# The second key norm of a pair, moved on GpSimd from behind the block solving into its twelfth step

## Chip, cores and metric

One core of one Trainium2 chip runs the whole program. The metric is the device time in microseconds of one execution; each time given for a kernel is the median of several.

## What is computed

A backbone block over 256 latent tokens with 256 context tokens, width 1024, in single precision. After a modulated RMS norm, one projection feeds two token mixers. The one that matters here is a gated delta rule over 8 heads, forward and backward:

```python
q, k, v = jnp.split(silu(centred_conv(qkv, conv_w)), 3, axis=-1)
q = l2norm(heads(q)) * (B_HEAD_DIM ** -0.5)
k = l2norm(heads(k))
...
m = jnp.where(strict, einsum('bhnik,bhnjk->bhnij', k_beta, k) * decay, 0.0)
t_inv = triangular_solve(eye + m, eye, left_side=True, lower=True, unit_diagonal=True)
u_val = t_inv @ (v * beta)
w_key = t_inv @ (k_beta * jnp.exp(gc)[..., None])
```

`l2norm` divides by the root of the sum of squares of a head's 128 channels, per token. The triangular inverse `t_inv` is needed per head, direction and chunk before the state recurrence can run. Behind the mixers come the merging projections, the residual, and a grouped mixture of experts with 16 experts, top 2.

## The kernel before, in words

Every engine has its own instruction stream, written out by hand; the streams meet in counting semaphores. The 8 heads are worked on as 4 pairs. The loop `for i in range(PAIRS - 1)` stands in each stream and overlaps two pairs: pair i is at its triangular inverse and its state recurrence, while pair j = i + 1 is projected, convolved and normalised. A "pair 0, 1 or 2" in this text is a turn i of that loop. A last stretch, i = 3, has no next pair beside it. The expert part follows, from about 568 us on.

**The norms.** For pair j there are four: keys of head 0 and of head 1 (`key` 0 and 1; 512 tokens in 4 tiles), queries of head 0 and of head 1 (2 and 3; 256 tokens). ScalarE sums squares out of PSUM (`squares`, L1207 to L1217) and raises `ksq_ready`; GpSimd adds a guard (L899) and takes the power -1/2 (L900) in `key_norm(n)` (L896 to L901), which first waits for `ksq_ready` and at its end raises `knorm_ready`; VectorE multiplies (`normed`, L1810 to L1818, at L1816) and raises `k_normed`; TensorE transposes the result (`turn_back`, L2583, the transposes at L2416).

**The inverse.** The scores of pair i are written to memory, and the 16 x 16 blocks on the diagonals come back, one block in each partition, 128 at a time. GpSimd inverts them in `solve_blocks()` (L921 to L941): 15 steps k = 0 to 14 of a product (L938) and a subtraction (L940), then a copy that turns them (L941) and raises `blocks_solved`. Each instruction of a step waits for the one ahead of it. `key_norm(0)` is called inside, ahead of step k = 4, for i < 3; at i = 3 another small norm is called ahead of k = 8. SP waits for `blocks_solved` in `move_solved` (L670) and stores the solved blocks in four DMAs, then issues two loads of weight halves, and in `move_inverse` (L676) waits for the four stores and issues four loads into `u_half` and four into `t_half`. TensorE merges the blocks to 32, 64 and 128 wide: `level_p(0)` (L2614; it waits for the first four loads, and for `k_normed`), `level_up(0)` (it waits for the other four), `level_p(1)`, `level_up(1)`, `last_p`, `last_up`, with VectorE's masks and updates between (L1849, L1858), and then the four steps of the state.

**The orders around the change.** GpSimd, a turn of the loop (L962 to L973): an output norm, `step_inputs(0)`, `step_inputs(1)`, `solve_blocks()`, `key_norm(1)`, `key_norm(2)`, `key_norm(3)`, `step_inputs(2)`, `step_inputs(3)`. VectorE (L2032 to L2046): `normed(0, 0)`, the taps of channel group 2, the subtraction of a weight half (L1699), its silu (L1806), the subtraction of another half, `normed(1, 1)`, `taps(3)`, `silu(3)`, `taps(4)`, a half, `silu(4)`, `masks(0)`. TensorE (L2902 to L2915): `turn_back(0, 0)`, transposes of group 2, half a chunk of modulation products, `turn_back(1, 1)`, `channels(4)`, transposes of group 3, `channels(5, 0)`, the other half chunk, `channels(5, 1)`, the fold of the chunk (one product in two records, which waits for a copy by ScalarE), `level_p(0)`, transposes of group 4, `level_up(0)`. SP's queue is in order too, so what stands behind `move_solved` in it, the weight halves included, is issued after it.

Of the kernel before, what the change touches and what calls it, by code (L numbers as in the profile page):

```python
# [28 lines left out]
PAIRS = HEADS // 2  # L29
# [64 lines left out]
def block_kernel(nc, x, c, ctx, c_ctx, w_ada, b_ada, norm1_g, norm2_g, w_in, a_ln_g, a_w_s, a_b_s,  # L94
# [3 lines left out]
    with stack:  # L98
# [164 lines left out]
        def lane_part(n):  # L263
            return lane[:, n * 512:(n + 1) * 512]
# [27 lines left out]
        def square(t):  # L292
            return t.rearrange("p (r c) -> p r c", r=BLOCK)
# [264 lines left out]
        def four(t):  # L558
            return t[:, :].rearrange("p (c n) -> p c n", c=4)

        SPLIT_UNITS = [n for n, (_, q, _) in enumerate(STREAM) if WIDTH[q] == WIDE]
        SPLIT_TOTAL = len(SPLIT_UNITS)
        WIDE_BEFORE = [WIDTH[:q].count(WIDE) for q in range(EXPERTS + 1)]
# [288 lines left out]
        def _(pool):  # L852
# [43 lines left out]
            def key_norm(n):  # L896
                pool.wait_ge(s["ksq_ready"], j * 4 + (n + 1))
                tiles = TILES if n < 2 else 2
                own.after(pool.tensor_tensor(key_lin[:, n, 0:tiles], key_sq[:, n, 0:tiles], guard[:, 0:tiles], ALU.add))  # L899
                pool.tensor_tensor(key_rs[:, n, 0:tiles], key_lin[:, n, 0:tiles], half_neg[:, 0:tiles], ALU.pow)\  # L900
                    .then_inc(s["knorm_ready"], 1)  # L901

            def step_inputs(pos):
                if pos == 0:
                    pool.wait_ge(s["pair_free"], i + 1)
                    pool.wait_ge(s["k_normed"], i * 4 + 2)
                    pool.wait_ge(s["v_copied"], i * 2 + 2)
                    pool.wait_ge(s["gate_dve"], 6)
                if pos >= 2:
                    pool.wait_ge(s["s_ready"], i * 3 + (pos - 1))  # L910
                for d in range(DIRS):
                    t = chunk_at(pos, d)
                    last = pool.tensor_tensor(v_beta[pos % 2][:, :, d, :], v_nat[i % 2][:, :, t, :],  # L913
                                              gates[:, BETA, t, 2 * i:2 * i + 2, d:d + 1].to_broadcast([P, 2, P]), ALU.mult)
                    if pos < TILES - 1:
                        last = pool.tensor_tensor(k_dec[pos % 2][:, :, d, :], k_nat[i % 2][:, :, t, :],
                                                  gates[:, EXP_REST, t, 2 * i:2 * i + 2, d:d + 1].to_broadcast([P, 2, P]),
                                                  ALU.mult)
                last.then_inc(s["step_ready"], 1)

            def solve_blocks():  # L921

                x, y = square(solved_blocks), square(blocks)
                if i == 0:
                    own.after(pool.memset(lane_part(7), 0.0))
                pool.wait_ge(s["m_ready"], i * TILES + TILES)
                own.after(pool.memset(solved_blocks, 0.0))
                own.after(pool.memset(solved_blocks[:, 0:256:BLOCK + 1], 1.0))
                pool.wait_ge(s["landed_blocks"], 32 * i + 32)
                own.after(pool.tensor_copy(y[64:128], square(raw_blocks)[64:128].rearrange("p r c -> p c r")))  # L930
                for k in range(BLOCK - 1):
                    if k == 4 and i < PAIRS - 1:
                        key_norm(0)
                    if k == 8 and i == PAIRS - 1:
                        v_norm()
                    rows_, cols_ = BLOCK - 1 - k, k + 1
                    product_ = block_product[:, 0:rows_ * cols_].rearrange("p (r c) -> p r c", r=rows_)
                    own.after(pool.tensor_tensor(product_, y[:, k + 1:, k:k + 1].to_broadcast([P, rows_, cols_]),  # L938
                                                 x[:, k:k + 1, 0:k + 1].to_broadcast([P, rows_, cols_]), ALU.mult))
                    own.after(pool.tensor_tensor(x[:, k + 1:, 0:k + 1], x[:, k + 1:, 0:k + 1], product_, ALU.subtract))  # L940
                pool.tensor_copy(square(turned_blocks), x.rearrange("p r c -> p c r")).then_inc(s["blocks_solved"], 1)  # L941

            def o_norm(p):
                pool.wait_ge(s["o_squared"], p + 1)
                own.after(pool.tensor_scalar(o_stat[:, 1, :], o_stat[:, 0, :], 4.0 / P, 4 * EPS, ALU.mult, ALU.add))
                pool.tensor_tensor(o_stat[:, 2, :], o_stat[:, 1, :], half_neg[:, 0:4], ALU.pow).then_inc(s["o_power"], 1)

            def v_norm():
                pool.wait_ge(s["v_moments"], 1)
                own.after(pool.tensor_scalar(ln_rs[:, 0, :], ln_mv[:, :, 1], EPS, None, ALU.add))  # L950
                pool.tensor_tensor(ln_rs[:, 1, :], ln_rs[:, 0, :], half_neg[:, 0:2], ALU.pow).then_inc(s["v_power"], 1)

            i = j = 0
# [8 lines left out]
            for i in range(PAIRS - 1):  # L962
                j = i + 1
                if i:
                    o_norm(i - 1)
                step_inputs(0)
                step_inputs(1)
                solve_blocks()
                key_norm(1)
                key_norm(2)  # L970
                key_norm(3)
                step_inputs(2)
                step_inputs(3)  # L973
            i = PAIRS - 1
            o_norm(PAIRS - 2)
            step_inputs(0)
            step_inputs(1)
            solve_blocks()
            step_inputs(2)
            step_inputs(3)  # L980
# [2240 lines left out]
```

## Time and profile before

| | us |
|---|---|
| median of 3 runs | 894.23 (892.73 to 895.08) |
| the profiled execution itself | 892.19 |
| its span in the profile | 890.5 |
| TensorE products busy | 779.6 (88%), mean granted clock 0.959 |
| VectorE / ScalarE / GpSimd busy | 525.3 / 428.5 / 209.4 |

Busy time is what an engine spent inside instructions; a wait is not in it. The timelines give each instruction's start and length, and in brackets how long its engine had been idle and what released it; "issue" stands there when the profile shows nothing that did. PE is TensorE, DVE VectorE, ACT ScalarE, POOL GpSimd, SPq the DMA issues of SyncE. The view of line 587 gives the time from a DMA's issue to its landing. The three turns follow each other at a distance of about 109 us: the product in `level_p(0)` starts at 145.80, 253.91 and 362.60.

### The profile page before, as it was taken

What the parts mean: (1) busy time and instruction counts of PE and PEld (TensorE: products, weight loads), DVE (VectorE), ACT (ScalarE), POOL (GpSimd) and SP (SyncE); (2) the same over time, 40 slices, a digit from 0 to 9 for tenths busy, and PEclk for the clock granted to TensorE, in tenths of its full rate; (3) what the DMA queues carried; (4) which work ended last, traced back from release to release, by engine and by line L of the source; (5) the groups of instructions that cost most, each with busy time, mean ns of one, the idle gap of its engine ahead of it and who ended that gap; (6) DMA issues with size and microseconds to landing.
All of it is one profiled execution on the core that took longest, in us unless ns stands there. A gap on an engine that the chain in (4) does not pass through costs nothing. (4 is left out here: it accounts for less than half of the span.)

```text
span 890.5 us, 16008 instructions
## 1 busy us (share of the span) xinstructions
PE 779.6 (88%) x6416; PEld 640.8 (72%) x6416; DVE 525.3 (59%) x778; ACT 428.5 (48%) x758; POOL 209.4 (24%) x367
## 2 busy tenths in 40 slices
PE   3998998999989998899769998967999989899980
PEld 1678876899758996699769778856776666577750
DVE  2497576357753586545564447658884265357725
ACT  2575653448434474345832335454664356336531
POOL 3103170103701136112330102011612122212212
PEclk9999999999999999999988999987999999989995
DMA  9968369436693356934866558862799999999954
GB/s 313 298 217 231 106 167 202 126 83 152 153 225 93 94 148 167 233 81 117 272 140 171 160 150 264 330 259 95 294 351 418 419 421 420 419 400 410 420 215 144
DMA packets 182678, 208.80 MB, mean 234 GB/s; under 512 B 50702, under 2 KB 155831, under 8 KB 169673
## 3 DMA queue, kind: packets, MB, share of 16 engines
q1 hardware_dynamic: 180249, 203.54, 70.2%
q0 software_dynamic: 2352, 4.20, 1.3%
q8 instruction: 52, 0.85, 0.4%
q14 instruction: 25, 0.20, 0.1%
HBM read 190.64 MB, written 21.27 MB: 238 GB/s over the span
## 5 line engine op out<-in xcount | busy, mean ns | idle before, releaser
L2413 PE MATMUL bank<-hT,half_hi 128*128 128x256 f32 (+1 forms) x1024 | 227.9, 318 | 4.0 <-ACT z_raw L1243 2.3
L2413 PEld LDWEIGHTS bank<-hT,half_hi 128*128 128x128 f32 x1024 | 166.0, 191 | 18.6 <-issue 2.9
L2413 PE MATMUL bank<-hT,half_lo 128*128 128x256 f32 (+1 forms) x512 | 159.0, 311 | 0.0
L1699 DVE TENSOR_TENSOR half_lo<-half_raw,half_hi 128x1024 fp32r<-128x1024 f32 x88 | 108.7, 1237 | 40.7 <-ACT half_hi L1127 40.3
L2145 DVE TENSOR_TENSOR w_lo<-raw,w_hi 128x2048 fp32r<-128x2048 f32 x36 | 85.4, 2381 | 71.7 <-ACT w_hi L1568 71.7
L2413 PE MATMUL bank<-lane 64*64 64x64 f32 (+2 forms) x2096 | 101.2, 235 | 16.7 <-issue 6.4
L2413 PEld LDWEIGHTS bank<-lane 64*64 64x64 f32 (+2 forms) x2096 | 92.7, 147 | 29.5 <-issue 18.2
L1127 ACT CAST half_hi<-half_raw 128x1024 fp32r<-128x1024 f32 x88 | 91.9, 1047 | 31.8 <-PE bank L2413 20.7
L2413 PEld LDWEIGHTS bank<-hT,half_lo 128*128 128x128 f32 x512 | 97.5, 190 | 5.5
L1568 ACT CAST w_hi<-raw 128x2048 fp32r<-128x2048 f32 x36 | 68.7, 1908 | 42.2 <-DMA raw<-in_w_e_dram 24.8
L1795 DVE SCALAR_TENSOR_TENSOR chan<-bank,conv_col,chan 128x508 f32<-128x508 f32 (+3 forms) x96 | 63.1, 658 | 6.7 <-ACT chan L1196 4.2
L2413 PE MATMUL bank<-w_hi,window 128*128 128x512 f32 x192 | 63.1, 396 | 0.0
L2413 PE MATMUL bank<-w_lo,window 128*128 128x512 f32 x192 | 62.0, 397 | 0.2 <-DVE w_lo L2145 0.2
L913 POOL TENSOR_TENSOR lane<-v_nat,gates 128x256 f32<-128x256 f32 x32 | 25.0, 787 | 122.0 <-DVE lane L1879 100.2
L2413 PE MATMUL bank<-raw,narrow_window 128*64 128x256 f32 x448 | 51.2, 381 | 0.0
L2145 DVE TENSOR_TENSOR w_lo<-raw,w_lo 128x2048 fp32r<-128x2048 f32 x18 | 43.5, 2417 | 5.2 <-ACT w_lo L1568 5.1
L2413 PEld LDWEIGHTS bank<-raw,narrow_window 128*64 128x64 f32 x448 | 31.4, 137 | 18.6 <-issue 3.6
L2413 PEld LDWEIGHTS bank<-w_hi,window 128*128 128x128 f32 x192 | 36.1, 188 | 9.5 <-POOL narrow_window L1032 0.8
L2413 PEld LDWEIGHTS bank<-w_lo,window 128*128 128x128 f32 x192 | 35.6, 189 | 8.3 <-DVE w_lo L2145 0.6
L1568 ACT CAST w_lo<-raw 128x2048 fp32r<-128x2048 f32 x18 | 34.3, 1906 | 11.2 <-PE bank L2413 8.2
L2413 PE MATMUL bank<-w_lo,act_hi 128*128 128x512 f32 x108 | 38.8, 414 | 0.4 <-DVE w_lo L2145 0.4
L899 POOL TENSOR_TENSOR key_lin<-key_sq,guard 128x4 f32<-128x4 f32 (+1 forms) x16 | 5.5, 345 | 121.8 <-ACT sq_junk L1215 121.5
(362 smaller groups left out, 1375.4 us busy)
## 6 DMA issues: line engine op xcount, KB each, us to landing
raw<-in_w_e_dram SPq DMA_DIRECT2D x96, 1024.0 KB, 11.0
half_raw<-in_w_in_dram SPq DMA_DIRECT2D x64, 512.0 KB, 5.0
half_raw<-in_w_ada_dram SPq DMA_DIRECT2D x32, 512.0 KB, 4.7
raw<-in_w_ada_dram SPq DMA_DIRECT2D x8, 1024.0 KB, 11.3
dense<-staged SPq DMA_DIRECT2D x32, 128.0 KB, 4.5
half_raw<-in_w_proj_a_dram SPq DMA_DIRECT2D x8, 512.0 KB, 5.3
half_raw<-in_w_proj_b_dram SPq DMA_DIRECT2D x8, 512.0 KB, 5.0
half_raw<-in_w_out_dram SPq DMA_DIRECT2D x8, 512.0 KB, 7.1
```

The source lines that it names most:

```text
L899: own.after(pool.tensor_tensor(key_lin[:, n, 0:tiles], key_sq[:, n, 0:tiles], guard[:, 0:tiles], ALU.add))
L913: last = pool.tensor_tensor(v_beta[pos % 2][:, :, d, :], v_nat[i % 2][:, :, t, :], gates[:, BETA, t, 2 * i:2 * i + 2, d:d + 1].to_broadcas ...
L1127: act.copy(half_hi[m % HBUF][:, :], half_raw[n % HRING][:, :]).then_inc(s["half_high"], 1)
L1568: act.copy(e_hi[k % WBUF][:, :], slots[n % SLOTS_AHEAD][:, :]).then_inc(s["hi_ready"], 1)
L1699: dve.tensor_tensor(half_lo[m % HBUF][:, :], half_raw[n % HRING][:, :], half_hi[m % HBUF][:, :].bitcast(F32), ALU.subtract).then_inc(s["ha ...
L1795: ins = dve.scalar_tensor_tensor(out=y[:, :, a:b], in0=ps[:, :, a + o:b + o], scalar=conv_col[:, CONV_KIND[n // 2], 2 * j + n % 2, tap:tap ...
L2145: dve.tensor_tensor(e_lo[k % WBUF][:, :], slots[n % SLOTS_AHEAD][:, :], e_hi[k % WBUF][:, :].bitcast(F32), ALU.subtract)\
L2413: return nc.tensor.matmul(dst, lhsT, rhs, start=start, stop=stop)
```

## The change

The call of `key_norm(1)` that stood behind `solve_blocks()` in turns 0, 1 and 2 now stands inside it, ahead of the product of step k = 11, where it waits for the same squares. Steps 11 to 14, the copy at the end of the solving and everything behind keep their order. The last turn and the norms of the first pair, ahead of the loop, are as they were.

```diff
                 for k in range(BLOCK - 1):
-                    if k == 4 and i < PAIRS - 1:
-                        key_norm(0)
+                    if k in (4, 11) and i < PAIRS - 1:
+                        key_norm(0 if k == 4 else 1)
                     if k == 8 and i == PAIRS - 1:
                         v_norm()
...
                 solve_blocks()
-                key_norm(1)
                 key_norm(2)
                 key_norm(3)
```

## Rows read from the trace of the kernel before

**Rows 1.** Busy table of the page: time, share of the span, instructions of each engine.
```profile
PE 779.6 (88%) x6416; PEld 640.8 (72%) x6416; DVE 525.3 (59%) x778; ACT 428.5 (48%) x758; POOL 209.4 (24%) x367
```

**Rows 2.** Timeline of GpSimd (start us, us, line, form), pairs 0 and 1.
```profile
129.45 0.27 POOL L938 TENSOR_TENSOR lane<-lane 128x48 f32<-128x48 f32 x1
129.80 0.29 POOL L940 TENSOR_TENSOR lane<-lane 128x48 f32<-128x48 f32 x1
...
132.05 0.61 POOL L941 COPY lane<-lane 128x256 f32<-128x256 f32 x1
132.62 0.20 POOL L899 TENSOR_TENSOR key_lin<-key_sq,guard 128x4 f32<-128x4 f32 x1
132.90 1.02 POOL L900 TENSOR_TENSOR key_rs<-key_lin,half_neg 128x4 f32<-128x4 f32 x1
...
234.97 0.60 POOL L938 TENSOR_TENSOR lane<-lane 128x48 f32<-128x48 f32 x1
235.65 1.24 POOL L940 TENSOR_TENSOR lane<-lane 128x48 f32<-128x48 f32 x1
...
239.71 1.01 POOL L900 TENSOR_TENSOR key_rs<-key_lin,half_neg 128x4 f32<-128x4 f32 x1
```

**Rows 3.** Timeline of ScalarE, last of the second key's squares, pairs 0 and 1.
```profile
123.12 0.23 ACT L1215 ACTIVATION_READ_ACCUMULATOR sq_junk<-bank 128x1 f32 x1
...
230.26 0.24 ACT L1215 ACTIVATION_READ_ACCUMULATOR sq_junk<-bank 128x1 f32 x1
```

**Rows 4.** Timeline of VectorE, idle before and its releaser in brackets, pairs 0 and 1.
```profile
133.95 0.69 DVE L1816 TENSOR_TENSOR k_nat<-bank,key_rs 128x512 f32<-128x512 f32 x1 [5.09 <-POOL key_rs L900]
...
235.52 1.23 DVE L1699 TENSOR_TENSOR half_lo<-half_raw,half_hi 128x1024 fp32r<-128x1024 f32 x1
...
240.75 0.69 DVE L1816 TENSOR_TENSOR k_nat<-bank,key_rs 128x512 f32<-128x512 f32 x1 [4.01 <-POOL key_rs L900]
```

**Rows 5.** Timeline of TensorE, transposes of the second key's normalised form, three pairs.
```profile
134.69 0.74 PE L2416 MATMUL bank<-ident,k_nat 128*128 128x128 f32 x4 [2.37 <-DVE k_nat L1816]
...
241.50 0.65 PE L2416 MATMUL bank<-ident,k_nat 128*128 128x128 f32 x4 [2.01 <-DVE k_nat L1816]
...
351.29 0.66 PE L2416 MATMUL bank<-ident,k_nat 128*128 128x128 f32 x4 [2.90 <-DVE k_nat L1816]
```

**Rows 6.** Timeline of TensorE, first product of the merging, three pairs.
```profile
145.80 2.08 PE L2413 MATMUL bank<-lane 64*64 64x64 f32 x64 [0.64 <-issue]
...
253.91 3.15 PE L2413 MATMUL bank<-lane 64*64 64x64 f32 x64 [2.34 <-issue]
...
362.60 2.08 PE L2413 MATMUL bank<-lane 64*64 64x64 f32 x64 [1.27 <-issue]
```

**Rows 7.** Timeline of SP's queue, first store and first loads of the solved blocks, pair 0.
```profile
132.69 0.61 SPq L587 DMA_DIRECT2D inverse_turned<-lane  x1
...
137.59 3.75 SPq L587 DMA_DIRECT2D lane<-inverse  x4
```

**Rows 8.** Issues of line 587 one by one: fourth load of each pair, and landing.
```profile
L587 SPq DMA_DIRECT2D lane<-inverse x1: 867/867/867, 140.5 to 140.5; - x1
DMA to landing us min/median/max: 5.2/5.2/5.2
...
L587 SPq DMA_DIRECT2D lane<-inverse x1: 1281/1281/1281, 248.6 to 248.6; - x1
...
L587 SPq DMA_DIRECT2D lane<-inverse x1: 911/911/911, 357.3 to 357.3; - x1
```

**Rows 9.** Timeline of TensorE, first scores of the next pair, behind pairs 0 and 1.
```profile
199.11 0.68 PE L2413 MATMUL bank<-kT 128*128 128x128 f32 x4 [0.24 <-DVE lane L1897]
...
308.06 0.68 PE L2413 MATMUL bank<-kT 128*128 128x128 f32 x4 [0.24 <-DVE lane L1897]
```

**Rows 10.** Windows of TensorE: stretch, busy (count), granted clock, DMA share, GB/s.
```profile
255.00:256.00 1.00, 1.00 (x25) 0.50 0.93 237
```

**Rows 11.** DMA issues of the page: stores of the solved blocks, KB each, us to landing.
```profile
inverse<-lane SPq DMA_DIRECT2D x8, 64.0 KB, 2.8
```

## The prediction

> **What bounds the kernel now.** I read the busy table first: TensorE is busy for 88% of the span and everything else far less [rows 1]. That says TensorE's queue sets the time, but only where it is not waiting; what a move on GpSimd is worth is read where TensorE waits in the stretch touched. The chain that ended last covers only the tail of the kernel, so I followed the engines' timelines through the three pairs i = 0, 1, 2 instead.
>
> GpSimd: the block solving runs in 15 steps of two instructions. In pair 0 its twelfth step (k = 11) starts at 129.45, the last copy, which releases the solved blocks, ends at 132.05 + 0.61 = 132.66, and only then comes the second key norm, 132.62 to 132.90 + 1.02 = 133.92 [rows 2]. Its input was ready long before: the last of the squares that feed it ended at 123.35 in pair 0 and 230.50 in pair 1 [rows 3]. Pair 2 repeats pair 0 in all of this, 217 us later.
>
> VectorE: its multiplication by this norm waits for it 5.09 us in pair 0 (pair 2 the same) and 4.01 in pair 1 [rows 4], and TensorE's transposes behind that multiplication wait 2.37, 2.01 and 2.90 us [rows 5]. These are the waits that the edit goes at, 7.28 us in sum.
>
> TensorE further on: the first product of the block merging (64 records of 64x64) starts after idle times of 0.64, 2.34 and 1.27 us for which the view names no releaser [rows 6]. This is the place that decides. The product needs the solved blocks back from memory: GpSimd's copy, four stores by SP, the wait for them, four loads of the one inverse, four of the other. In pair 0 SP issued those first four loads from 137.59 on [rows 7], the fourth at 140.5, and it landed 5.2 us later, at 145.7 [rows 8]; the product starts at 145.80. In pairs 1 and 2 the fourth load was issued at 248.6 and 357.3 and took 5.2 us again [rows 8], so it landed at 253.8 and 362.5, against starts at 253.91 and 362.60 [rows 6]. Three times out of three the product starts within 0.1 us of the landing. So the end of the solving, through eight DMA steps, sets where TensorE gets on, and TensorE already arrives early.
>
> **The change part by part.** *Taken from behind the solving:* two instructions and one wait in each of three pairs. *Put in front of the twelfth step:* the same. No DMA is issued by the norm and no other queue's order changes. The added wait costs nothing: the squares are ready 6.1 and 4.5 us before the twelfth step in pairs 0 and 1 [rows 2, 3], and they don't depend on GpSimd's solving. Queued behind it are eight instructions of solving and the copy, for which SP waits.
>
> *What comes earlier.* Norm ready in pair 0 at 129.45 + 1.28 = 130.73 in place of 133.92, so 3.2 us earlier. Pair 2, a copy of pair 0, the same. Pair 1 is different. There VectorE subtracts a half (two inputs in SBUF) from 235.52 to 236.75 [rows 4], and the second instruction of GpSimd's step, at 235.65, takes 1.24 us in place of about 0.30 [rows 2]. The norm's power will stand in that place. If it is held up until the subtraction ends and then needs its 1.01 us, the norm is ready at about 237.75, 3.0 earlier than 239.71 + 1.01 = 240.72 now. TensorE's three waits of rows 5 then go, and the transposes start when its queue reaches them.
>
> *What comes later.* The solving's end, by the norm's length. From the start of its addition to the end of its power it is 133.92 - 132.62 = 1.30, from the copy's end 133.92 - 132.66 = 1.26 [rows 2]: 1.28 taken. Pairs 0 and 2 pay 1.28 each. In pair 1 the norm holds the queue from 234.97 to 237.75, 2.78 us, and the step behind it gets back the block it suffers now: it takes 235.65 + 1.24 - 234.97 = 1.92 us where the same step in pair 0 takes 129.80 + 0.29 - 129.45 = 0.64, so 2.78 - 1.28 = 1.50. Sum: 1.28 + 1.50 + 1.28 = 4.06 us. The bounds of pair 1's term are 0 (R2) and 2.78.
>
> *What lies on the path.* All of the later part, none of the earlier one. SP stands waiting at the copy and issues the first store at 132.69, 0.03 us behind it [rows 7], so stores, loads and landing shift as one, and so does the product. The earlier normalisation gives TensorE work up to the product sooner, and it then waits there: idle in front of the product becomes about 0.64 + 2.37 + 1.28 = 4.3 us in pair 0, some of it in front of the small fold ahead of the product. The cover of those 7.28 us is thus the round trip of the solved blocks. Behind the product everything hangs on it in TensorE's order: the masks, the other levels, the four state steps with dense products between. From the product to the next pair's first scores it is 199.11 - 145.80 = 53.31 us in pair 0 [rows 9], and I find no wait in between for anything that would not shift too.
>
> *The clock.* In pair 1, where TensorE had idled 2.34 us ahead of the product, the granted clock was 0.50, that is 1.2 GHz, in the microsecond after 255.0 [rows 10]; the product took 3.15 us in place of 2.08 [rows 6], and product to next scores took 308.06 - 253.91 = 54.15 us [rows 9], 0.84 more than in pair 0. With longer idle ahead of the product, pairs 0 and 2 may now fall as well. Below: none, because a wait of 2.90 us in pair 2 [rows 5] was followed by no fall. Above: 1.5 us in each pair, the 3.15 - 2.08 = 1.07 of the product and, as an estimate, half as much for what follows it. I take 0.84 in one of the two pairs.
>
> Sum: 4.06 + 0.84 = 4.9 us slower. Against the profiled execution's own 892.19 us (span 890.5) that is 897.1; the median of the runs is 894.23, 2.0 above it, so I forecast 894.23 + 4.9 = **899.1**.
>
> **The rivals.** Within 0.3% means within 2.7 us here, about what a measurement of this kernel tells from no change.
>
> *R1, faster: the product is not held by the round trip.* For it: the view names no releaser. If these loads needed only what the stores of the same blocks do, 2.8 us in the median [rows 11], the fourth would land at 140.5 + 1.28 + 2.8 = 144.6, 1.2 us before the present start, while TensorE, which now arrives at 145.80 - 0.64 = 145.16, would be there some 3 us earlier: 1.2 x 3 = 3.6 us gained, 890.6. It decides from a landing under 3.9 us (5.2 - 1.28). The Trainium skill (DMA: Bandwidth & Descriptors, Anatomy of one DMA) gives a fixed 2.0 us plus bytes over 436 GB/s for DMAs that GpSimd issues, an estimate of 2.3 us for 128 KB, and by it the gain would stand. The trace, 5.2 us for the load [rows 8], speaks against that rule here. Against it otherwise: three landings within 0.1 us of three starts. Chance 0.05.
>
> *R2, no change that can be measured: pair 1 costs nothing.* The norm's power sits out the very block which the step suffers today, and is not held up beyond it; with 1.28 in each of the other pairs and no fall of the clock that makes 2.6 us, 896.8. Shorter issues of the eight loads would help: the first four take SP 3.75 us in pair 0 [rows 7], and any of that could shrink when VectorE's work has moved. Against it: the solving still gains two instructions in every pair. Chance 0.19.
>
> *R3, the added wait bites:* if the squares came after the twelfth step, the solving would stop for them. With 4.5 us of lead in the tightest pair [rows 2, 3] this would need ScalarE to run that much later, so I put it inside the upper end.
>
> *R4, a larger loss:* the mechanism of the forecast with the clock low in all three pairs, 4.06 + 3 x 1.5 = 8.6 us less the 0.84 that pair 1 pays already, 7.7: 901.9.
>
> **How the numbers follow.** Forecast and R4 together 0.76, R2 0.19, R1 0.05. Slower by over 0.3% 0.76, within 0.3% 0.19, faster 0.05. The range reaches down to just under R2's time, since medians of three scatter by about 1 us (892.73 to 895.08), and up to R4's: 895.9 to 902.3.
>
> **What would show it.** Right: the norm stands in front of the twelfth step's product; VectorE's wait for it shrinks to about 1.9 us in pairs 0 and 2 and to about 1 in pair 1; TensorE's waits of 2.37, 2.01 and 2.90 are gone; the first merging product starts 1.3, about 2.8 and about 4.1 us later than now, each time within 0.1 us of the fourth load's landing, with over 2 us of idle before it; product to next scores 53.3 to 54.2. In pair 1 the norm's power takes over 1.5 us. Wrong: the product starts earlier than now, or a wait behind it shrinks by what it was late.

## The result, and the profile of the changed kernel

The changed kernel takes 901.88 us (median of 4 runs, 901.61 to 902.08) against 894.65 for the kernel before in the same comparison (4 runs): a ratio of 1.0069 (95% interval 1.0039 to 1.0099). Timed once more in the second group of experiments it was 902.11 (10 runs) against 896.36, a ratio of 1.0059 (1.0038 to 1.0080). So by the ratios the move costs 5.3 to 6.2 us; the medians themselves stand 7.2 and 5.8 us apart. (Here and below the ratio is not the quotient of the two medians; the two differ by up to 0.0016.) The profiled execution took 901.61 us, 9.4 more than the profiled one of before (892.19, which lay 2.5 under that kernel's median). In the changed file the lines of VectorE and TensorE stand one lower.

The busy table hardly moves: TensorE 784.9 us where it was 779.6 [rows 1], over a span 9.5 us longer.

```profile
span 900.0 us, 16011 instructions
PE 784.9 (87%) x6416; PEld 646.3 (72%) x6416; DVE 525.1 (58%) x778; ACT 427.7 (48%) x758; POOL 209.2 (23%) x367
```

GpSimd's timeline (start us, us, line, form), pair 0, pair 1, and the first key norm of pair 2:

```profile
129.46 0.20 POOL L899 TENSOR_TENSOR key_lin<-key_sq,guard 128x4 f32<-128x4 f32 x1
129.74 1.02 POOL L900 TENSOR_TENSOR key_rs<-key_lin,half_neg 128x4 f32<-128x4 f32 x1
130.74 0.26 POOL L938 TENSOR_TENSOR lane<-lane 128x48 f32<-128x48 f32 x1
...
133.31 0.63 POOL L941 COPY lane<-lane 128x256 f32<-128x256 f32 x1
...
237.43 2.04 POOL L900 TENSOR_TENSOR key_rs<-key_lin,half_neg 128x4 f32<-128x4 f32 x1
...
242.03 0.63 POOL L941 COPY lane<-lane 128x256 f32<-128x256 f32 x1
...
339.25 1.87 POOL L900 TENSOR_TENSOR key_rs<-key_lin,half_neg 128x4 f32<-128x4 f32 x1
```

In pair 0 the norm stands ahead of the step of 48 elements and the copy ends at 133.94, 1.28 later than before [rows 2]. In pair 1 the power takes 2.04 us. In pair 2 it is the *first* norm, which the diff doesn't touch, that takes 1.87: the pair's work now stands differently against VectorE's, and the power met a half subtraction. VectorE's timeline (idle before and its releaser in brackets) has both meetings, and the second norm's multiplication, which now waits 1.93 us and less instead of 5.09 and 4.01 [rows 4]:

```profile
130.79 0.69 DVE L1815 TENSOR_TENSOR k_nat<-bank,key_rs 128x512 f32<-128x512 f32 x1 [1.93 <-POOL key_rs L900]
...
237.37 1.23 DVE L1698 TENSOR_TENSOR half_lo<-half_raw,half_hi 128x1024 fp32r<-128x1024 f32 x1
239.50 0.69 DVE L1815 TENSOR_TENSOR k_nat<-bank,key_rs 128x512 f32<-128x512 f32 x1 [0.91 <-POOL key_rs L900]
...
339.00 1.24 DVE L1698 TENSOR_TENSOR half_lo<-half_raw,half_hi 128x1024 fp32r<-128x1024 f32 x1 [0.26 <-ACT half_hi L1126]
```

TensorE's timeline: the transposes of rows 5 no longer wait in pairs 0 and 1 and wait 0.68 us in pair 2. The small fold, which did not wait before, now waits 2.83, 2.77 and 3.01 us, and behind it the first merging product of each pair waits about 2 (rows 6 before):

```profile
132.28 0.66 PE L2415 MATMUL bank<-ident,k_nat 128*128 128x128 f32 x4
...
143.47 1.02 PE L2412 MATMUL bank<-lane,fold_bias 128*1 128x512 f32 x2 [2.83 <-ACT lane L1349]
146.68 3.68 PE L2412 MATMUL bank<-lane 64*64 64x64 f32 x64 [2.19 <-issue]
...
255.32 3.68 PE L2412 MATMUL bank<-lane 64*64 64x64 f32 x64 [2.06 <-issue]
...
350.65 0.66 PE L2415 MATMUL bank<-ident,k_nat 128*128 128x128 f32 x4 [0.68 <-DVE k_nat L1815]
...
366.14 3.68 PE L2412 MATMUL bank<-lane 64*64 64x64 f32 x64 [1.97 <-issue]
```

The product takes 3.68 us in all three pairs, where it took 2.08, 3.15 and 2.08. The windows of TensorE (stretch, length, busy and count, granted clock, DMA share, GB/s) say why: half the clock, that is 1.2 GHz, behind idle time each time.

```profile
145.00:150.00 5.00, 3.32 (x62) 0.50 1.25 225
...
254.00:260.00 6.00, 4.67 (x74) 0.50 1.12 289
364.00:370.00 6.00, 4.03 (x66) 0.50 1.21 242
```

SP's queue, pair 0, and the landing of the third and fourth corner load of pairs 0 and 2 (one fence for the queue, one for the answers by line):

```profile
133.97 0.60 SPq L587 DMA_DIRECT2D inverse_turned<-lane  x1
...
139.08 3.31 SPq L587 DMA_DIRECT2D lane<-inverse  x4
```

```profile
L587 SPq DMA_DIRECT2D lane<-inverse x2: 737/806/875, 140.7 to 141.5; - x2
...
DMA to landing us min/median/max: 5.1/5.1/5.1
...
L587 SPq DMA_DIRECT2D lane<-inverse x2: 734/826/917, 360.0 to 360.8; - x2
...
DMA to landing us min/median/max: 5.0/5.2/5.3
```

The fourth load lands at 141.5 + 5.1 = 146.6 in pair 0 and at 360.8 + 5.3 = 366.1 in pair 2 (in pair 1 250.9 + 4.3 = 255.2), against products at 146.68, 366.14 and 255.32. The product is still held by the landing. It starts 0.9, 1.4 and 3.5 us later than before.

**Where the time went.** Each pair is cut at four places: the pair's first scores, the end of GpSimd's last copy, the first merging product, and the next pair's first scores. Sums over the three pairs, in us, from one profiled execution each. It is the table that the rest of this text reads; the lower rows are experiments told below, and the column `spare` is explained there.

| kernel | `spare` | scores to copy | copy to product | product to next scores | all three |
|---|---|---|---|---|---|
| before | no | 122.1 | 40.9 | 160.9 | 323.9 |
| after | no | 126.9 | 38.5 | 166.0 | 331.5 |
| after, again (e6) | no | 127.4 | 39.5 | 165.2 | 332.0 |
| after, idle filled (e4) | no | 128.1 | 41.1 | 162.0 | 331.1 |
| the same, again (e15) | no | 127.1 | 41.3 | 160.1 | 328.5 |
| after, pair 2 undone (e5) | no | 124.8 | 39.4 | 163.3 | 327.5 |
| before, idle filled (e13) | no | 121.5 | 41.0 | 158.5 | 320.9 |
| before, a stand-in ahead of step 12 (e1) | yes | 125.3 | 40.7 | 164.2 | 330.1 |
| before, four stand-ins (e7) | yes | 137.2 | 39.3 | 160.5 | 337.0 |
| norm by VectorE (e2) | yes | 120.7 | 38.4 | 164.1 | 323.2 |
| the same, again (e14) | yes | 120.6 | 38.0 | 162.0 | 320.5 |
| norm by VectorE, stand-in behind the copy (e11) | yes | 121.2 | 39.1 | 163.2 | 323.5 |
| norm by VectorE, idle filled (e12) | yes | 119.4 | 40.1 | 162.5 | 322.0 |
| both early norms by VectorE (e3) | yes | 116.4 | 46.9 | 167.1 | 330.4 |

Three things differ between before and after: the solving ends 4.8 us later in sum (5.3 in the second profile), what follows the product is 5.2 (4.3) longer, and the way from the copy to the product is 2.5 (1.5) shorter. Together that is 7.5 (8.1) us of the two profiles, more than the 5.3 to 6.2 of the ratios; the profiled execution of before lay 2.5 under its kernel's median.

### The profile page after: what moved, and what is told of

It is laid out like the page before. It is cut to its first block and busy times, and to the rows that moved or that the text cites. A ratio compares the mean times of both kernels' runs of the same rounds, so it can differ in the third digit from the quotient of the medians.

```text
span 900.0 us, 16011 instructions
## 1 busy us (share of the span) xinstructions
PE 784.9 (87%) x6416; PEld 646.3 (72%) x6416; DVE 525.1 (58%) x778; ACT 427.7 (48%) x758; POOL 209.2 (23%) x367
## 5 line engine op out<-in xcount | busy, mean ns | idle before, releaser
L2412 PE MATMUL bank<-hT,half_lo 128*128 128x256 f32 (+1 forms) x512 | 158.5, 310 | 0.0
L2412 PE MATMUL bank<-lane 64*64 64x64 f32 (+2 forms) x2096 | 106.8, 246 | 15.9 <-issue 12.3
L2412 PEld LDWEIGHTS bank<-lane 64*64 64x64 f32 (+2 forms) x2096 | 98.3, 157 | 29.1 <-issue 19.7
```

The lines of the kernel that those rows point to most:

```text
L2412: return nc.tensor.matmul(dst, lhsT, rhs, start=start, stop=stop)
```

## The experiments

Twelve runs in three groups of four (e1, e2, e4, e5; e3, e6, e7, e11; e12 to e15), five rounds each; the kernels of a group share the chip and the runs of before (medians 895.5, 896.36 and 895.67 us). Single runs of one kernel scatter by some 2.5 us (standard deviation of the runs of before in each group: 2.4 to 2.7), so ratios with their intervals carry the verdicts, and one profile alone carries none of a microsecond.

| label | what | us | ratio to before (95%) |
|---|---|---|---|
| e1_stand_in | a norm's length added ahead of step 12 | 896.48 | 1.0004 (0.9978 to 1.0030) |
| e2_norm1_vector | second norm by VectorE | 891.49 | 0.9959 (0.9936 to 0.9981) |
| e4_after_filled | changed kernel, idle TensorE filled | 898.83 | 1.0036 (1.0011 to 1.0061) |
| e5_third_pair_undone | change in pairs 0 and 1 alone | 898.14 | 1.0035 (1.0009 to 1.0061) |
| e6_after_again | changed kernel | 902.11 | 1.0059 (1.0038 to 1.0080) |
| e7_four_stand_ins | four norms' length added | 907.80 | 1.0144 (1.0108 to 1.0181) |
| e3_norms_0_1_vector | first and second norm by VectorE | 897.10 | 0.9999 (0.9976 to 1.0022) |
| e11_norm1_vector_stand_behind | e2 and a norm's length behind the copy | 893.38 | 0.9982 (0.9962 to 1.0003) |
| e12_norm1_vector_filled | e2, idle TensorE filled | 896.08 | 1.0011 (0.9988 to 1.0035) |
| e13_before_filled | before, idle TensorE filled | 894.31 | 0.9996 (0.9973 to 1.0020) |
| e14_norm1_vector_again | e2 once more | 890.58 | 0.9943 (0.9923 to 0.9964) |
| e15_after_filled_again | e4 once more | 898.85 | 1.0043 (1.0020 to 1.0067) |

The theory going in was the forecast's own: the lengthened solving is the whole loss, the earlier norm is worth nothing, and the clock adds a little. The rivals: the earlier norm is worth something, and the clock is worth much more.

**A second difference in seven of the kernels.** e1, e2, e3, e7, e11, e12 and e14 also allocate a small tile, `spare`, for what the added instructions write:

```
         key_rs = sb("key_rs", [P, 4, TILES])
+        spare = sb("spare", [P, 2, TILES])
```

It takes 32 bytes in each partition and is allocated ahead of `lane`, the tile that the scores leave from and the inverses come back to. The DMAs that read or write `lane` take other times with it. The four stores of pair 0's scores are issued at 105 us, before any edited instruction has run; here they are in e4 (without the tile) and in e1 (with it), of one group and chip:

```profile
L587 SPq DMA_DIRECT2D problem_rows<-lane x4: 359/458/1071, 105.4 to 107.5; - x4
DMA to landing us min/median/max: 2.8/3.0/3.8
...
L588 SPq DMA_DIRECT2D problem_rows<-lane x4: 360/442/546, 105.4 to 107.5; - x4
DMA to landing us min/median/max: 2.4/2.5/3.3
```

Their mean is 3.12 or 3.13 us in each of the seven kernels without the tile (before and the changed kernel among them) and 2.67 or 2.68 in each of the seven with it. The four loads of the transposed inverse in the last turn, which no run edits, take 4.8 to 5.0 us in the mean against 3.0 to 3.6. The fourth corner load takes 5.1 to 6.3 against 3.9 to 4.5 in pair 0, 4.6 to 5.4 against 3.1 to 4.1 in pair 2, and about the same in pair 1. Why the tile does this is not shown, and no run has the tile alone. So a comparison within one of the two families shows what the edit does; a comparison across them, as of e1, e2, e7 or e11 with before, holds the tile's effect as well.

**e1: the lengthened solving alone.** The norm stays where it was; two instructions of its shape on unused data go ahead of step 12.

```
                     if k == 4 and i < PAIRS - 1:
                         key_norm(0)
+                    if k == 11 and i < PAIRS - 1:
+                        own.after(pool.tensor_tensor(spare[:, 0, :], guard[:, :], guard[:, :], ALU.add))
+                        own.after(pool.tensor_tensor(spare[:, 1, :], spare[:, 0, :], half_neg[:, 0:TILES], ALU.pow))
```

> The kernel before, with two instructions of the norm's form on GpSimd ahead of the twelfth step of pairs 0, 1 and 2 that write to a spare tile; the second key norm stays behind the solving. My theory (the end of the solving sets the first merging product through the DMA round trip): GpSimd's last copy comes 1.3 us later in each pair against its block landing, the product 0.9 to 1.3 later, with no more idle ahead of it than before, since the norm is late as well; time before + 3 to 4 us, and what is left up to the changed kernel's 901.9 is the share of the earlier norm (longer idle, lower clock). Rival A (the loss comes from the low clock after longer idle, the added instructions are hidden): within 1 us of before. Rival B (the round trip doesn't hold the product): within 1 us of before, product starts unmoved.

Measured: 1.0004, which is 0.4 us and, by the interval, between -2 and +2.7. That is less than 3 to 4. The solving did grow: from GpSimd's copy of the landed blocks to its last copy it is 58.0 us over the three pairs, against 53.2 before and 58.1 in the changed kernel. But the stretch ahead of that copy is 1.7 us shorter than before, part of it by the faster stores, so this is no clean test of the solving's length against before. Nor is it the changed kernel without its gain. With the norm left behind the solving, the norm is late by the stand-in's length too, and TensorE with it. In pair 2 the fourth load was issued at 359.9 and landed 3.1 us later, at 363.0; the product started 2.0 us after that, straight behind the fold, with no idle time:

```profile
L588 SPq DMA_DIRECT2D lane<-inverse x1: 637/637/637, 359.9 to 359.9; - x1
...
DMA to landing us min/median/max: 3.1/3.1/3.1
```

```profile
364.04 1.02 PE L2417 MATMUL bank<-lane,fold_bias 128*1 128x512 f32 x2
364.99 2.08 PE L2417 MATMUL bank<-lane 64*64 64x64 f32 x64
```

Pairs 0 and 1 are alike: landed 145.0 and 254.7, product 146.75 and 255.91. Here TensorE's own queue holds the product, not the loads. The clock was whole at the product but not ahead of it: 0.50 from 134.3 to 140.9 in pair 0, behind a wait of 3.11 us at the transposes, and alike in the other pairs.

**e7: four times the dose.** The edit of e1 with the two instructions in a loop of four.

> The kernel before, with its norm where it was, and four additions and four powers of the norm's shape, on data that nothing uses, ahead of the twelfth step in each middle pair. From the table of the first stand-in (one of each: first scores to the solving's copy +0.7 to +1.3 us, whole kernel +0.4 to +1) four are worth some 5.2 us of solving per pair. Theory A (the solving's end lies on the path one for one): each pair's first merging product comes 5.2 us later, the next pair's first scores as well, and the whole is 15 us or more longer, 910 or more, plus some clock. Rival B (a part of the way from the copy to the next scores gives it back, as it seemed to with one stand-in): under 11 us longer in all, the product later by 5.2 a pair, but next scores less.

Measured: 1.0144, 12.9 us (9.7 to 16.2). GpSimd's timeline in pair 0 shows the dose, and the table that the solving grew by 15.1 us in sum (122.1 to 137.2):

```profile
132.93 0.20 POOL L937 TENSOR_TENSOR spare<-guard 128x4 f32<-128x4 f32 x1
133.21 1.01 POOL L938 TENSOR_TENSOR spare<-spare,half_neg 128x4 f32<-128x4 f32 x1
134.29 0.27 POOL L943 TENSOR_TENSOR lane<-lane 128x48 f32<-128x48 f32 x1
...
136.88 0.60 POOL L946 COPY lane<-lane 128x256 f32<-128x256 f32 x1
```

Against before that is 12.9 / 15.1 = 0.85 us of time for 1 us of solving, between theory A's 1 and rival B's, but with the tile's effect in it. Against e1, which has the tile too, four doses in place of one cost 1.0144 - 1.0004 = 0.0140, 12.5 us (about 4 either way, by the two intervals), and GpSimd's stretch from the landed blocks to its last copy grew from 58.0 to 70.4, by 12.4. That is one for one: the solving's length is on the path. As in e1, part of the way there is TensorE's: its transposes waited 7.2 to 8.0 us for the norm behind the solving.

**e2 and e14: the norm off GpSimd.** VectorE forms the second norm from the same squares, right ahead of its multiplication: an addition, a first guess of the inverse root from the bits, and three Newton steps, eleven instructions.

```
             def normed(n, key):
+                if i < PAIRS - 1 and j and key in (1,):
+                    dve.wait_ge(s["ksq_ready"], j * 4 + (key + 1))
+                    x_, y_, t_ = key_lin[:, key, :], key_rs[:, key, :], spare[:, 0, :]
+                    own.after(dve.tensor_tensor(x_, key_sq[:, key, :], guard[:, :], ALU.add))
+                    own.after(dve.tensor_scalar(y_.bitcast(mybir.dt.int32), x_.bitcast(mybir.dt.int32), -0.5, 1597463007.0,
+                                                ALU.mult, ALU.add))
+                    for n_ in range(3):
...
                 solve_blocks()
-                key_norm(1)
                 key_norm(2)
```

> The kernel before, with the second key norm of the three pairs formed on VectorE (a start value from the bits and three Newton steps, 11 small instructions) right ahead of the multiplication that needs it, and off GpSimd. The norm is early and the solving is not delayed. My theory: VectorE's 5, 4 and 5 us of waiting shrink to 1 to 2 us, TensorE's waits of 2.37, 2.01 and 2.90 us go, and the product still starts within 0.3 us of where it started before, 0.1 behind the landing of the fourth load; the time is before plus what the clock costs, 0 to +3 us. Rival B (the product follows TensorE's own work): product 2 to 3 us earlier in each pair, before - 6 to - 9 us.

> The kernel in which VectorE forms the second norm, unaltered, once more. First: 891.5 us, 0.9959 (0.9936 to 0.9981). If that gain is real, 0.994 to 0.998 again; with a stand-in behind the copy it was 0.9982. If it was scatter, 0.998 to 1.002.

Measured: 0.9959, and once more 0.9943, 3.7 and 5.1 us faster than before. This is the version that beats both kernels. Expected was 0 to +3. The gain is real, but the kernel has the tile as well, so it is not shown to be the norm's. VectorE's timeline shows the norm made in 2.6 us, and its multiplication without a wait, 2.9 us earlier than before [rows 4], of which 1.2 is this pair's earlier start:

```profile
235.31 0.22 DVE L1814 TENSOR_TENSOR key_lin<-key_sq,guard 128x4 f32<-128x4 f32 x1
...
237.69 0.17 DVE L1820 SCALAR_TENSOR_TENSOR key_rs<-spare,key_rs 128x4 f32<-128x4 f32 x1
237.89 0.69 DVE L1829 TENSOR_TENSOR k_nat<-bank,key_rs 128x512 f32<-128x512 f32 x1
```

The product starts with the landing here too, 356.6 + 4.0 = 360.6 against 360.66 in pair 2:

```profile
L588 SPq DMA_DIRECT2D lane<-inverse x2: 722/789/856, 355.8 to 356.6; - x2
...
DMA to landing us min/median/max: 4.0/4.0/4.0
```

```profile
360.66 2.08 PE L2426 MATMUL bank<-lane 64*64 64x64 f32 x64 [1.09 <-issue]
```

What changed is the landing: from the copy to the product it is 38.4 and 38.0 us in sum where before has 40.9. The fourth load alone took 4.6 and 4.3 us in the mean of the three pairs where before has 5.2, which is most of that, and the way from the first scores to the landed blocks, which the norm does not touch, is 1.7 and 2.6 us shorter. Both fit what the tile does in the other kernels, though single profiles vary by nearly as much (e13, without it, has 1.6 us less in the second of them). As an estimate: e1 stands 0.4 us above before with 4.8 us more solving, so at one for one the tile alone would be worth about 4.4 us, as much as e2 gains. And within the family e1 stands 4.7 us above e2 and e14 with 4.2 us more solving. That leaves about nothing, within some 3 us, for the earlier norm and the shorter queue behind the copy together.

**e11: the earlier norm alone.** e2, and behind the copy, where the norm was, two instructions of its length.

```
                 solve_blocks()
-                key_norm(1)
+                own.after(pool.tensor_tensor(spare[:, 1, :], guard[:, :], guard[:, :], ALU.add))
+                own.after(pool.tensor_tensor(spare[:, 1, :], spare[:, 1, :], half_neg[:, 0:TILES], ALU.pow))
                 key_norm(2)
```

> The kernel in which VectorE forms the second norm (891.5 us, 0.9959 of before), and in which GpSimd now has an addition and a power of the norm's shape, on data that nothing uses, behind the solving's copy, where the norm was. The solving and GpSimd's queue behind it are as long as in the kernel before; only the norm comes earlier. Theory A, on which the prediction stood (the earlier norm is worth nothing): 895 to 896, as before; what gained was GpSimd's shorter queue behind the copy. Rival B (the earlier norm itself gains, by TensorE's work ahead of the merging coming earlier): 891 to 892.

Measured: 0.9982 (0.9962 to 1.0003), 1.6 us less than before (the medians are 3.0 apart), between the two expectations. Since the tile is in this kernel too, the 1.6 us can't be put down to the earlier norm; whether that is worth anything stays open. Within the family, e11 stands 2 to 3.5 us above e2 and e14, and those go with the two instructions behind the copy. By which wait was not traced. The changed kernel lacks these two instructions behind its copy as well, so its GpSimd queue there is e2's and not e11's.

**e4 and e15: the clock.** The changed kernel with products that nothing reads where TensorE idles, 18 ahead of the fold and 14 ahead of the product.

```
+                filler(18)
                 ada_fold(2 * i + 0)
+                filler(14)
                 level_p(0)
```

where filler(n) issues n products of 128 rows by 256 columns into a bank that is free.

> The changed kernel, with products nobody reads (128x256, into a free bank) on TensorE ahead of the fold (18) and ahead of the first merging product (14) of each pair, so that it idles less there. Theory of the clock: product starts as in the changed kernel (within 0.5 us against the solving), its 3.68 us fall back to 2.08, product to next scores 53.3 to 53.5 in place of 54.3, 54.3 and 57.4; time 901.9 - 2 to - 5 us. Rival A2 (the low clock was hidden behind the landing of the other four loads): no more than 1 us won. Rival C (fillers only delay): 1 us or more slower than the changed kernel.

> The changed kernel with TensorE's idle time ahead of the fold and the first merging product filled (18 and 14 products of 256 columns), unaltered, once more. First 1.0036 (1.0011 to 1.0061), against 1.0069 and 1.0059 for the changed kernel unfilled. Theory (some 2 us of the loss are the clock's): 1.003 to 1.004 again. Rival (the clock's fall costs nothing that shows): 1.005 to 1.008, as unfilled.

Measured: 1.0036 and 1.0043, against 1.0059 and 1.0069 unfilled: the means are 0.0024 apart, 2.2 us, within the 2 to 5 expected at its lower end. The four intervals together leave about 0.0025 either way, so no difference at all lies just at the edge; no group holds both kernels, and only the order agrees in all four comparisons. The windows of e4 (columns as above) show the clock whole in all three pairs, and the product takes 2.08 us:

```profile
148.00:153.00 5.00, 4.08 (x121) 1.00 0.99 306
258.00:264.00 6.00, 4.81 (x146) 1.00 1.03 298
369.00:375.00 6.00, 4.57 (x137) 1.00 1.14 281
```

Behind the product the table has 162.0 and 160.1 us, back to before's 160.9, from 166.0 and 165.2: 4.5 us less in the mean. Only 1.3 of them lie in pairs 0 and 1 together; 3.2 lie in pair 2, where the unfilled kernel has a further stall (below). Not all of that need be the clock's: filling the kernel before (e13), where one product alone had met the low clock, shortened its part behind the product by about 2.3 us, 1.3 of it in that pair. Against it stands the landing, which came later: the fourth load took 6.3, 5.5 and 4.6 us in e4, and copy to product grew from 38.5 and 39.5 to 41.1 and 41.3. The net is the 2.2.

**e13: the control for the fillers.** Ten of them ahead of the product in the kernel before.

> The kernel before with 10 products of 256 columns, whose sum nothing reads, ahead of the first merging product in each pair. It is the control of the filled version of the changed kernel: there the fillers cost the clock's fall in three pairs, here in one. If the clock's fall is a cost of its own, this gains 0 to 1 us on before (pair 1's product back at 2.08 us). If the fillers gain in another way, the gain is as large as in the changed kernel (some 2 us). If they are in the way, it is slower by up to 3 times 1.1 us less what was idle.

Measured: 0.9996 (0.9973 to 1.0020): no gain shows, as expected for one pair's clock, though the interval would allow 2.4 us. The products took 2.08 us in all three pairs. The low clock behind the transposes' wait, which the fillers don't reach, was still there in pairs 0 and 2.

**e12: fillers on the best version.** e2 with 4 and 10 fillers.

> The kernel in which VectorE forms the second norm (0.9959 of before when first timed), with 4 products of 256 columns, whose sum nothing reads, ahead of TensorE's small fold and 10 more ahead of the first merging product in each pair, where TensorE idled 1.4, 2.5 and 1.1 us. The theory that the clock's fall behind idle TensorE is a cost of its own: no product at the low clock, and 1 to 2 us less than the same kernel unfilled in this group. Rival: the fillers only take the place of idle time, and the two are equal within 1 us; if they reach past the landing of the loads, this one is slower by what they reach.

Measured: 1.0011, beside 0.9943 for the unfilled kernel of the same group: 5.5 to 6 us *slower*, where 1 to 2 faster was expected. All three products took 2.08 us, so the clock did what was wanted there; it fell once later, to 0.50 from 265.2 to 268.4. Fillers that reached past the landing explain little: the products started 0.2, 0.1 and 0.9 us behind it. The three pairs of its profile took 322.0 us against 320.5, and what follows the fourth pair's first scores 477.9 against 475.4. Where these microseconds come from is not found. It also means that the 2.2 us of e4 and e15 are what the clock cost less whatever fillers cost there.

**e5: the third pair undone.** The second norm ahead of step 12 in pairs 0 and 1, behind the copy in pair 2.

```
-                    if k in (4, 11) and i < PAIRS - 1:
+                    if (k == 4 or k == 11 and i < 2) and i < PAIRS - 1:
                         key_norm(0 if k == 4 else 1)
...
                 solve_blocks()
+                if i == 2:
+                    key_norm(1)
                 key_norm(2)
```

> The changed kernel with the norm of pair 2 put back behind the solving; pairs 0 and 1 as changed. From the traces the next pair's first scores were 1.86, 1.57 and 7.59 us late behind the three pairs. If pair 2 truly costs 6 us (its norm 1.3, a first norm held up by a VectorE subtraction, and 4 us behind the product): 896 to 897 us. If what cost 4 us behind the product in pair 2 was a stall that can fall in any pair and moves with the shift of pairs 0 and 1: 898 to 900. If each pair costs a third: 899.5.

Measured: 1.0035 (1.0009 to 1.0061), 3.1 us for two pairs, against 5.3 to 6.2 for three. By the pair that is 1.6 and 1.8 to 2.1; it fits a loss in every pair, and the interval is too wide to say more of the third. The time, 898.14, lies where a stall that moves to another pair was expected, but its trace has no such stall: 54.9, 54.3 and 54.2 us from the product to the next scores.

**e6** is the changed kernel again.

> The changed kernel once more, unaltered, so that it stands beside the same runs of the kernel before as the three other kernels of this group. The first comparison gave a ratio of 1.0069 (1.0039 to 1.0099); two relatives of it, one with idle TensorE filled and one with the third pair undone, gave 1.0036 and 1.0035. Theory A (the norm's length lies on the path in all three pairs, and the clock falls with it): a ratio of 1.005 to 1.010, and the clock at 0.50 behind the first merging product in all three pairs. Rival B (the first comparison was mostly scatter between runs; the length is partly given back): a ratio of 1.001 to 1.004.

Measured: 1.0059, theory A; the product was slow in all three pairs again (3.68 us each), and the landing held it (147.3, 257.4 and 368.4 against 147.40, 257.47 and 368.42).

**e3: both early norms by VectorE.** The edit of e2 for keys 0 and 1 (with the tile, so it is read against e2), and no key_norm(0) in the solving.

> The kernel before with both key norms of the q/k tiles 0 and 1 of the middle pairs formed on VectorE, eleven short instructions each, right ahead of the multiplication that uses them; GpSimd keeps norms 2 and 3. With the second norm alone on VectorE the time was 891.5, 0.9959 of before. This takes the first norm's 1.28 us out of the solving as well. Theory A (the solving's length is on the path, one for one): three times 1.28 lower again, some 887.5 to 888.5, less what eleven instructions of VectorE in front of the first norm's transposes cost. Rival B (the solving's length has slack; what gained was the earlier norm or the shorter queue behind the copy): 891 to 892, no lower than with the second norm alone.

Measured: 0.9999, level with before and 3.6 us above e2 by the ratios (5 to e14), so neither expectation held. From the copy to the product it loses 8.5 us against e2, 6.0 of them in pair 1, and that pair tells why. From the copy of the landed blocks at 223.80 GpSimd needs 14.9 us to the end of its last copy, at 238.69, where e2 needs 18.0. But SP stands at a load of raw weights ahead of the stores, which needs VectorE to be done with the buffer, and VectorE has the first norm's eleven instructions ahead of that (2.3 us). The three views are GpSimd's, VectorE's and SP's timelines:

```profile
238.06 0.63 POOL L940 COPY lane<-lane 128x256 f32<-128x256 f32 x1
```

```profile
240.70 1.23 DVE L1697 TENSOR_TENSOR half_lo<-half_raw,half_hi 128x1024 fp32r<-128x1024 f32 x1 [0.17 <-ACT half_hi L1125]
```

```profile
241.95 0.37 SPq L588 DMA_DIRECT2D half_raw<-in_w_ada_dram  x1
242.37 0.60 SPq L588 DMA_DIRECT2D inverse_turned<-lane  x1
```

The half subtraction ends at 241.93, the load goes at 241.95, and the first store at 242.37, 3.7 us behind a copy that was ready. A queue in written order took what the solving had gained.

## Why the prediction was right, and where it was off

The forecast was 899.1 us (895.9 to 902.3), slower by over 0.3% with 0.76; the time is 901.88, slower by 0.6 to 0.7%. The path was right, the solving's end through the DMA round trip to the product; two of its terms, the solving's and the clock's, were too small.

*The norm's place and its waits: right.* The norm is ready 3.2 us sooner in pair 0 and 1.25 in pair 1, where 3.0 was foreseen: the power did stand through the half subtraction and took 2.04 us, but the pair began 1.9 us later by then, which accounts for the rest. VectorE waits 1.93, 0.91 and 1.92 us, as named; TensorE's three waits are gone but for 0.68 us. In the second profile (e6) the norm's power missed the subtraction of pair 1 and took 1.01 us. The Trainium skill (SBUF — State Buffer, SBUF: two separate sides) has a GpSimd instruction that reads SBUF fully blocked on a shared port pair for as long as a VectorE instruction with two SBUF inputs runs, if VectorE started first. The trace agrees: 238.60 - 237.43 = 1.17 blocked and 1.01 of work make 2.18, measured 2.04; in pair 2 340.24 - 339.25 = 0.99 and 1.01 make 2.00, measured 1.87.

*The product is held by the landing of the fourth load: right.* In the changed kernel and in every kernel with an early norm that was not overfilled, start and landing agree within 0.2 us. In e1, e7 and e13, whose TensorE came late, the product started up to 2.0 us behind the landing. So before stood close to a tie, as its idle time of 0.64 us said [rows 6].

*The solving's length, 4.06 us: too small by 0.7 to 1.2.* The profiles have 4.8 and 5.3 (4.9 and 4.5 from the landed blocks on). Pair 0 paid the 1.28, pair 1 1.34 for 1.50. Pair 2 was taken as a copy of pair 0 and paid 2.2: the first norm's power met a half subtraction, in both profiles of the changed kernel (1.87 us each time, against 1.01 in pair 0). With pair 2 undone (e5) it took 1.02 there. That the two shifted pairs ahead had moved the one engine against the other is my reading of it.

*The clock, 0.84 us in one pair: wrong in the number of pairs.* It fell in all three, which is what R4 described (901.9); its price of 1.5 a pair fits the sum behind the product (4.5 us, filled against unfilled) and not the pairs one by one: 1.8 in pair 0, -0.5 in pair 1, 3.2 in pair 2. The whole time gives 2.2 for all three. The step that failed reads: "because a wait of 2.90 us in pair 2 was followed by no fall". It took one pair for the rule. The kernel before has the low clock straight behind the wait of 2.37 us of pair 0 [rows 5] (window of TensorE, columns as above):

```profile
135.20:138.40 3.20, 3.20 (x17) 0.50 0.86 119
```

There TensorE still came to the product 0.64 us early, so it cost nothing that shows. In the changed kernel the fall lies at the product and in what follows it. How long TensorE was idle doesn't settle it alone: in pair 2, waits of 1.69 us at the fold and 1.09 at the product left the product at 2.08 us in e2, and waits of 1.56 and 1.21 had it at 3.68 in e11.

*"All of the later part, none of the earlier one": not settled, and the fixed round trip behind it wrong.* The forecast took 5.2 us for each fourth load. In the two profiles of the changed kernel it took 5.1, 4.3 and 5.3, and 5.4, 4.8 and 5.4; the product started 0.9, 1.4 and 3.5 us later than before in the first, where 1.3, 2.8 and 4.1 were named. From copy to product that kernel is 2.5 and 1.5 us shorter than before, 1.8 and 1.2 of it in pair 1. This gives back a part of the solving's delay, but it is not shown to come from the earlier norm: in e13, with the norm late and no `spare`, the way from the copy to the landing is 38.5 us in sum, against 40.7 before and 38.2 and 39.2 in the changed kernel. In sum: 4.8 for the solving and 2.2 for the clock are 7.0, less the 1.5 to 2.5 of the shorter way 4.5 to 5.5, measured 5.3 to 6.2. The terms are from different groups and single profiles, with intervals of 2 us, so the sum is a check and no proof.

*The rivals.* R1, faster, would have needed a product that the landing doesn't hold; the landing held it. By the Trainium skill (DMA: Bandwidth & Descriptors, Anatomy of one DMA) R1 had 2.3 us as an estimate for one load. The traces do not agree, and the measurement decides: no fourth load landed in under 3.1 us. R2 wanted pair 1 to be free; it paid 1.34. R3: no wait for the squares appears in front of the moved norm.

*Left open.* In pair 2 of both profiles of the changed kernel, and of e1, TensorE stands 1.38 to 1.67 us ahead of a later group of 103 small products and no releaser is named; before has 0.20 there. It explains part of why pair 2 took 57.4 and 55.9 us from the product to the next scores, where pairs 0 and 1 took 54.3 to 54.9. In the first of the two profiles the granted clock was also 0.50 behind it, from 383.8 to 387.0, and not in the second. The filled kernels, with as late a solving, lack the extra time (53.6 and 53.3). Nor is e12's loss explained. And the effect of `spare` on the whole time has no run of its own: before with the tile and nothing else would tell what the norm on VectorE is worth.

## What to carry to other kernels

Moving a short instruction from behind a serial chain into it lengthens the chain by all of it, and a release that comes earlier only helps if nothing else holds the reader: look for the later wait before counting the earlier one. Time won ahead of such a wait turns into idle TensorE, and idle time just in front of dense work can cost the clock as well; look at what followed each wait of that kind in the trace, not at one of them. Moving the work to an engine outside the chain (here VectorE) keeps the chain short, but only helps as long as nothing in a queue of fixed order waits for that engine: the first norm moved in the same way lost the gain again at SP. And an experiment that needs a scratch tile needs a control that has the tile and nothing else; here the tile alone may be worth as much as what was being measured.

## What was not expected of the hardware

- A tile of 32 bytes a partition, allocated ahead of `lane`, changed the time of the DMAs behind it: four stores from `lane` went from 3.13 to 2.68 us in the mean, four loads into it from 4.8 to 5.0 down to 3.0 to 3.6. For the stores all fourteen kernels fall into these two groups to within 0.01 us. Two kernels whose solving ended together in pair 0 (133.94 in the changed one, 133.78 in e14, which has the tile) started the product at 146.68 and 145.44.
- Eleven VectorE instructions of 128x4 take 2.3 to 2.6 us in a chain, one every 0.20 us, twice what GpSimd's two take (1.28).
- A kernel that kept TensorE at full clock at the product through idle time was no faster for it (e12: 5.5 to 6 us slower than its unfilled twin), though in the changed kernel the same filling gained 2.2.
